# A delta rule whose inverse starts from 8x8 blocks inverted on VectorE

### What is the reference?

```python
def chunked_gated_delta_rule(q, k, v, g, beta):      # 6 heads, 8 chunks of 64 tokens
    ...
    lower = jnp.where(strict, jnp.einsum("nbhcd,nbhed->nbhce", kb, k) * decay, 0.0)
    a_mat = lower + jnp.eye(CHUNK, dtype=lower.dtype)
    rhs = jnp.concatenate([vb, kb * jnp.exp(gc)[..., None]], axis=-1)
    sol = lax.linalg.triangular_solve(a_mat, rhs, left_side=True, lower=True, unit_diagonal=True)
    u, w = sol[..., :dv], sol[..., dv:]
    ...

def reference(x, mem, ...):                          # h = x (512 x 2048)
    u = rms_norm(h, norm_mix[l])
    p = u @ w_in[l]
    ...                                              # forgetting attention, memory attention
    o_gdn = gated_deltanet(gqkv, gz, ga, gb, ...)    # calls chunked_gated_delta_rule
    ...
    h = h + mix @ w_out[l]
    gate, up = jnp.split(rms_norm(h, norm_ffn[l]) @ w_gate_up[l], 2, axis=-1)
    h = h + (jax.nn.silu(gate) * up) @ w_down[l]
```

### What was edited?

The function `const_array` drops three couplings and gains four masks. In visit 6, VectorE extracts the 8x8 diagonal blocks of all chunks and turns them so that one block lies on one partition; in visit 7 it inverts them by substitution, row by row; in visit 8 it writes them back as block-diagonal 64x64 matrices and transposes these. TensorE's levels 1 and 2 (visits 7 to 10) are gone; levels 3 to 5 keep their visits. The small product `at_ps`, which stood behind level 1's first step, is now alone in visit 7.

```diff
--- before.py
+++ after.py
@@ -186,6 +186,10 @@
 assert len(EARLY_AT) == len(EARLY_PLACES)
 BLOCK_OF = {u: i for i, b in enumerate(BLOCKS) for u in b}
 
+BASE = 8
+LEVEL0 = 3
+N_LEVELS = 6 - LEVEL0
+
 CONST = {}
 
 
@@ -202,7 +206,12 @@
         "neg_u": np.where(r <= c, 0.0, MASKED),
     }
 
-    for l in range(6):
+    parts["base_neg"] = np.where((r // BASE == c // BASE) & (r % BASE > c % BASE), -1.0, 0.0)
+    parts["base_eye"] = np.repeat(np.eye(BASE).reshape(1, -1), P, 0)
+    parts["base_block"] = t[:, None] % 4 == np.arange(4)[None, :]
+    parts["base_half"] = t[:, None] // 32 % 2 == np.arange(2)[None, :]
+
+    for l in range(LEVEL0, 6):
         s = 1 << l
         parts[f"pair{l}"] = (r // (2 * s) == c // (2 * s)) & (r % (2 * s) >= s) & (c % (2 * s) < s)
     at = 0
@@ -316,6 +325,9 @@
         coup = work[:, 3072:4096].rearrange("p (l c j) -> p l c j", l=2, c=NCH)
         m_t = work[:, 3072:4096].rearrange("p (a c j) -> p a c j", a=2, c=NCH)
         inv = work[:, 4096:5120].rearrange("p (w c j) -> p w c j", w=2, c=NCH)
+        base_in = work[:, 4608:5120].rearrange("p (c h s j) -> p c h s j", c=NCH, h=2, s=4)
+        base_flat = [work[:, 4096 + 256 * i:4352 + 256 * i] for i in range(2)]
+        base_l, base_t, base_prod = (work[:, 4608 + 64 * i:4672 + 64 * i].rearrange("p (j i) -> p j i", j=BASE) for i in range(3))
         yb = work[:, 5120:5632].rearrange("p (c j) -> p c j", c=NCH)
         dec = b_sb = yb
         lt = work[:, 5632:6144].rearrange("p (c j) -> p c j", c=NCH)
@@ -892,25 +904,26 @@
                                                    v2[:, c].rearrange("p a t -> p (a t)"), K["ident"])
                     last.then_inc(sem("v_turned"), 1)
                 l, second = level(v)
-                if 1 <= l <= 5 and not second:
-                    pe.wait_ge(sem("coup_ready"), 5 * p + l)
-                    if l == 1:
+                done = N_LEVELS * p + l - LEVEL0
+                if v == 7:
+
+                    pe.wait_ge(sem("v_scaled"), p + 1)
+                    for a in range(2):
+                        last = mm(at_ps[rows[a], :], k2[:, NCH - 1, a], q2[:, a], start=True, stop=True)
+                    last.then_inc(sem("at_ready"), 1)
+                if LEVEL0 <= l <= 5 and not second:
+                    pe.wait_ge(sem("coup_ready"), done + 1)
+                    if l == LEVEL0:
                         pe.wait_ge(sem("inv0_turned"), p + 1)
                     else:
-                        pe.wait_ge(sem("inv_updated"), 5 * p + l - 1)
+                        pe.wait_ge(sem("inv_updated"), done)
                     for c in range(NCH):
                         for s in rows:
                             last = mm(y_ps[s, 64 * c:64 * c + 64], coup[s, (l - 1) % 2, c], inv[s, 0, c], start=True, stop=True)
                     last.then_inc(sem("y_ready"), 1)
-                    if l == 1:
-
-                        pe.wait_ge(sem("v_scaled"), p + 1)
-                        for a in range(2):
-                            last = mm(at_ps[rows[a], :], k2[:, NCH - 1, a], q2[:, a], start=True, stop=True)
-                        last.then_inc(sem("at_ready"), 1)
-                if 1 <= l <= 5 and second:
-                    pe.wait_ge(sem("y_copied"), 5 * p + l)
-                    if l == 1:
+                if LEVEL0 <= l <= 5 and second:
+                    pe.wait_ge(sem("y_copied"), done + 1)
+                    if l == LEVEL0:
 
                         pe.wait_ge(sem("at_scaled"), p + 1)
                     for c in range(NCH):
@@ -921,7 +934,7 @@
                 if v in B_AT:
                     c = B_AT.index(v)
                     if c == NCH - 1:
-                        pe.wait_ge(sem("inv_updated"), 5 * p + 5)
+                        pe.wait_ge(sem("inv_updated"), N_LEVELS * (p + 1))
                         pe.wait_ge(sem("at_scaled"), p + 1)
                         for s in rows:
                             last = mm(b_ps[s, :], inv[s, 1, c], a_sb[s, :], start=True, stop=True)
@@ -1243,8 +1256,8 @@
                     act.wait_ge(sem("k_silu"), h + 1)
                     fn(q_sq2, q2, ACT.Square, scale=HD * EPS ** 0.5)
                 l, second = level(v)
-                if 1 <= l <= 5 and not second:
-                    act.wait_ge(sem("y_ready"), 5 * p + l)
+                if LEVEL0 <= l <= 5 and not second:
+                    act.wait_ge(sem("y_ready"), N_LEVELS * p + l - LEVEL0 + 1)
                     fn(yb.rearrange("p c j -> p (c j)"), y_ps, ACT.Copy).then_inc(sem("y_copied"), 1)
                 if v == 8:
 
@@ -1507,6 +1520,35 @@
                 flat = [inv[:, w].rearrange("p c j -> p (c j)") for w in range(2)]
                 return nc.vector.transpose(flat[0], flat[1])
 
+            def base_blocks():
+
+                wide = K["base_neg"].unsqueeze(1).to_broadcast([P, NCH, CHUNK])
+                link(tt(base_in.rearrange("p c h s j -> p c (h s j)"), lt, wide, ALU.mult))
+                link(tt(base_flat[0].rearrange("p (j c s) -> p c s j", j=BASE, c=NCH), base_in[:, :, 0], base_in[:, :, 1], ALU.add))
+                link(nc.vector.transpose(base_flat[1], base_flat[0]))
+                link(nc.vector.tensor_reduce(base_l, base_flat[1].rearrange("p (j s i) -> p j i s", j=BASE, s=4), AX.X, ALU.add))
+
+            def base_inverse():
+
+                link(copy(base_t.rearrange("p j i -> p (j i)"), K["base_eye"]))
+                link(copy(base_t[:, 0, 1:2], base_l[:, 0, 1:2]))
+                for i in range(2, BASE):
+                    link(tt(base_prod[:, 0:i, 0:i], base_t[:, 0:i, 0:i],
+                            base_l[:, 0:i, i].unsqueeze(1).to_broadcast([P, i, i]), ALU.mult))
+                    link(nc.vector.tensor_reduce(base_t[:, 0:i, i], base_prod[:, 0:i, 0:i], AX.X, ALU.add))
+
+            def base_return():
+
+                link(tt(base_flat[0].rearrange("p (j s i) -> p j s i", j=BASE, s=4),
+                        base_t.unsqueeze(2).to_broadcast([P, BASE, 4, BASE]),
+                        K["base_block"].unsqueeze(1).unsqueeze(3).to_broadcast([P, BASE, 4, BASE]), ALU.mult))
+                link(nc.vector.transpose(base_flat[1], base_flat[0]))
+                for h in range(2):
+                    last = ts(base_in[:, :, h], base_flat[1].rearrange("p (j c s) -> p c s j", j=BASE, c=NCH),
+                              K["base_half"][:, h:h + 1], None, ALU.mult)
+                link(last)
+                return inv_turn()
+
             def conv(n, h, v):
 
                 p, a = divmod(h, 2)
@@ -1559,9 +1601,7 @@
                     dve.wait_ge(sem("decay"), p + 1)
                     tt(lt, gram, dec, ALU.mult).then_inc(sem("lt_ready"), 1)
                     dve.wait_ge(sem("lt_ready"), p + 1)
-                    link(tt(inv[:, 1], lt, wide(K["pair0"]), ALU.mult))
-                    link(tt(inv[:, 1], wide(K["ident64"]), inv[:, 1], ALU.subtract))
-                    inv_turn().then_inc(sem("inv0_turned"), 1)
+                    base_blocks()
                     dve.wait_ge(sem("v_turned"), p + 1)
                     for i in (1, 0):
                         cs = slice(4 * i, 4 * i + 4)
@@ -1575,9 +1615,12 @@
                     dve.wait_ge(sem("at_ready"), p + 1)
                     dve.wait_ge(sem("qg_exp"), p + 1)
                     tt(a_sb, at_ps, dqk, ALU.mult).then_inc(sem("at_scaled"), 1)
+                    base_inverse()
+                if v == 8:
+                    base_return().then_inc(sem("inv0_turned"), 1)
                 l, second = level(v)
-                if 1 <= l <= 5 and second:
-                    dve.wait_ge(sem("xy_ready"), 5 * p + l)
+                if LEVEL0 <= l <= 5 and second:
+                    dve.wait_ge(sem("xy_ready"), N_LEVELS * p + l - LEVEL0 + 1)
                     x = part(inv[:, 1], l, False)
                     xy = xy_ps.rearrange("p (c g j) -> p c g j", c=NCH, j=1 << l)
                     last = tt(x, x, xy, ALU.subtract)
@@ -1600,7 +1643,7 @@
                         last.then_inc(sem("q_new"), 1)
                 if v == 17:
 
-                    dve.wait_ge(sem("inv_updated"), 5 * p + 5)
+                    dve.wait_ge(sem("inv_updated"), N_LEVELS * (p + 1))
                     tt(inv[:, 0], inv[:, 1], bcl(kdf[:, p], CHUNK), ALU.mult).then_inc(sem("inv_scaled"), 1)
                 if v == 19:
                     dve.wait_ge(sem("m_ready"), p + 1)
@@ -1766,14 +1809,13 @@
                     tt(qs, q2, gq_row, ALU.mult).then_inc(sem("qg_ready"), 1)
                     pool.wait_ge(sem("lt_ready"), p + 1)
                     if p > 0:
-                        pool.wait_ge(sem("y_ready"), 5 * p)
-                    couple(p, 1)
-                    couple(p, 2)
-                if v in (8, 10, 12):
-                    l = v // 2 - 1
-
-                    pool.wait_ge(sem("y_ready"), 5 * p + l - 2)
-                    couple(p, l)
+                        pool.wait_ge(sem("y_ready"), N_LEVELS * p)
```

(6 more changed lines are left out.)

### What did one profiled run look like?

How to read it: one execution, slowest core, us unless ns; L and a number is a source line. 1 busy time by engine, 2 the same in 40 slices (tenths; PEclk the granted TensorE clock), 3 DMA queues, 4 the chain that set the end, 5 groups by cost and what they waited for, 6 DMA issues and landing times.

```text
span 929.9 us, 11999 instructions; the slowest of 8 cores (924.7 to 929.9 us)
## 1 busy us (share of the span) xinstructions
PE 795.8 (86%) x5022; PEld 496.3 (53%) x5022; DVE 328.3 (35%) x563; ACT 265.5 (29%) x441; POOL 62.0 (7%) x85
## 2 busy tenths in 40 slices
PE   5989999999999999999999889997667666666656
PEld 4767899888887888776785543332111111111111
DVE  4577766665745466635556121000000000000000
ACT  6665557535624434432333110100000000000000
POOL 3301100000201000200101000000000000000000
PEclk9999999999999999999999698999999999999999
DMA  9933766777433425132359999999999999999996
GB/s 270 332 90 122 193 207 205 245 232 249 127 102 112 123 68 150 47 125 91 93 159 322 339 339 326 341 340 333 331 343 338 341 334 336 337 337 338 342 333 231
DMA packets 42390, 223.76 MB, mean 241 GB/s; under 512 B 5675, under 2 KB 6059, under 8 KB 23393
## 3 DMA queue, kind: packets, MB, share of 16 engines
q1 hardware_dynamic: 38912, 218.65, 71.5%
q10 hardware_dynamic: 3425, 4.36, 2.0%
HBM read 222.42 MB, written 0.56 MB: 240 GB/s over the span
## 4 chain that ended last, share of the span: by engine, by line
PE 56%; DMA 34%; DVE 7%; ACT 2%; issue 1%; SPq 0%; ACTq 0%; DVEq 0%
PE psum L629 11%; DMA w_raw<-in_w_down 11%; PE psum L642 10%; PE psum L630 10%; PE psum L631 10%; DMA w_raw<-in_w_gate_up 7%; DMA out_raw<-in_w_gate_up 4%; DMA split_raw<-in_w_gate_up 4%; DMA big_raw<-in_w_gate_up 4%; DMA own_raw<-in_w_down 3%; PE psum L919 2%; PE psum L903 2%; DMA tokens<-in_x_t 2%; PE psum L648 1%; PE psum L647 1%
## 5 line engine op out<-in xcount | busy, mean ns | idle before, releaser
L629 PE MATMUL psum<-x_hl,w_hi 128*128 128x512 f32 x384 | 160.6, 418 | 13.0 <-DVE x_hl L1396 10.0
L630 PE MATMUL psum<-x_hl,w_hi 128*128 128x512 f32 x384 | 152.0, 396 | 0.0
L1065 ACT ACTIVATE w_hi<-w_raw 128x1024 fp32r<-128x1024 f32 (+1 forms) x128 | 117.9, 922 | 90.7 <-PE psum L648 45.1
L1390 DVE TENSOR_TENSOR w_lo<-w_raw,w_hi 128x1024 fp32r<-128x1024 f32 x88 | 107.3, 1223 | 48.2 <-ACT w_hi L1065 47.4
L1710 DVE TENSOR_TENSOR act_prod<-psum,work 128x256 f32<-128x256 f32 x11 | 4.7, 425 | 328.3 <-ACT work L1370 328.3
L629 PEld LDWEIGHTS psum<-x_hl,w_hi 128*128 128x128 f32 x384 | 72.9, 190 | 33.6 <-issue 16.0
L631 PE MATMUL psum<-x_hl,w_lo 128*128 128x512 f32 x224 | 89.0, 398 | 0.0
L1365 ACT ACTIVATE work<-psum,small 128x512 f32<-128x512 f32 x11 | 7.6, 689 | 272.6 <-PE psum L642 272.6
L630 PEld LDWEIGHTS psum<-x_hl,w_hi 128*128 128x128 f32 x384 | 73.2, 191 | 11.5
L642 PE MATMUL psum<-big_raw,work 128*64 128x512 f32 x232 | 56.6, 617 | 22.8 <-DMA big_raw<-in_w_gate_up 22.8
L631 PE MATMUL psum<-x_hl,w_hi 128*128 128x512 f32 x160 | 62.6, 391 | 0.0
(11 more groups left out here) (312 smaller groups left out, 1111.3 us busy)
## 6 DMA issues: line engine op xcount, KB each, us to landing
w_raw<-in_w_proj SPq DMA_DIRECT2D x108, 512.0 KB, 4.7
big_raw<-in_w_gate_up SPq DMA_DIRECT2D x29, 1024.0 KB, 33.3
big_raw<-in_w_down SPq DMA_DIRECT2D x19, 1024.0 KB, 33.9
tokens<-in_w_gate_up SPq DMA_DIRECT2D x17, 1024.0 KB, 33.4
split_raw<-in_w_gate_up SPq DMA_DIRECT2D x12, 1024.0 KB, 31.2
extra_raw<-in_w_gate_up SPq DMA_DIRECT2D x10, 1024.0 KB, 33.4
big_raw<-in_w_out SPq DMA_DIRECT2D x8, 1024.0 KB, 15.7
w_raw<-in_w_gate_up SPq DMA_DIRECT2D x8, 1024.0 KB, 32.6
```

The lines of the kernel that those rows point to most:

```text
L629: mm(dst, ahi, bhi, start=first, stop=False)
L630: mm(dst, ahi, blo, start=False, stop=False)
L1065: fn(split_slots(u)[0], raw_unit(u), ACT.Copy).then_inc(hi_done, 1)
L1390: tt(lo, raw_unit(u), hi.bitcast(F32), ALU.subtract).then_inc(lo_done, 1)
```

### What were the times without the change?

| what | value |
|---|---|
| time, median of 3 runs | 932.19 us (931.96 to 933.68) |
| the profiled execution | 931.71 us, span of its slowest core 929.9 us, the other cores 924.7 to 929.7 us |
| busy, share of the span | TensorE 86%, VectorE 35%, ScalarE 29%, GpSimd 7% |
| TensorE busy, 250 to 275 us and 386 to 410 us | 25.00 of 25 us, 23.85 of 24 us |
| VectorE busy, 372 to 386 us and 386 to 410 us | 12.66 of 14 us, 9.49 of 24 us |
| start to start of two projection matmuls, 128x512, near 376 us | 0.23 us |
| DMA share, 500 to 510, 510 to 558, 558 to 620, 620 to 930 us | 1.02, 0.99, 1.00, 0.98 |
| granted TensorE clock, 366 to 500 us, 510 to 558 us | 1.00, 0.82 |

### What did the forecast say?

The prediction took TensorE to bound the projection stage and the weight stream to bound from about 480 us. Gains of 4.9 + 3.0 = 7.9 us bring 932.2 to about 924.3 us; the range is 921.0 to 929.0.

### Faster or slower?

Change in run time: -0.51%.

The changed kernel takes 927.34 us (median of 4 runs, 927.08 to 928.84) against 932.72 us of the kernel before on the same chip: 5.4 us less, ratio 0.9949 with a 95% interval of 0.9936 to 0.9962, so 3.5 to 6.0 us. Forecast were 924.3 us and 7.9 us. The profiled execution has spans of 919.6 to 925.2 us on the eight cores.

What follows compares the result with a forecast made beforehand.

Steps and rivals of the forecast that it cites:

- The step price: Projection stage, second pair: each removed TensorE step costs 1.28 us, four cost 5.1 us.
- The first pair's term: First pair of heads, projection stage: about 4.9 us gained, since longer projection units hide VectorE's new work.
- The second pair's term: Second pair of heads, projection stage: 3.0 us gained, with TensorE waiting 1.3 us for VectorE's chain.
- The extraction of the 8x8 blocks: VectorE's chain: it takes as long as the three full-width operations that it replaces.
- The substitution: VectorE's chain, after the row with 64 columns: fourteen small linked operations, 2.8 us together.
- the way back to 64x64 matrices: End of VectorE's chain: product 0.42, transpose about 0.4, two scalings at 0.3, full turn 0.71; put at 2.3 us.
- The small operations: VectorE's chain: fourteen linked operations at about 0.2 us each; at 0.7 us each the kernel would take 938 us.
- The failed step: Third pair, under the output projection: its gain lies beside a full weight stream and is counted as nothing.
- the two mis-sized chain terms: Projection stage: the forecast gains of the first pair, 4.9 us, and of the second pair, 3.0 us.

### Why was the prediction right, and where it was too high?

**The cause of the gain.** The kernel became 5.4 us faster (932.72 to 927.34) because TensorE, which has no time to spare in the projection stage, drops four level steps in each of the first two pairs of heads. The stretch from a pair's Gram products (keys times keys, where its chain begins) to its level 5 (the last doubling of the inverse) shrank from 34.24 to 30.22 us in the first pair and from 31.31 to 29.16 in the second, 6.2 us together; the last projection matmul came at 485.0 in place of 491.0 us, and the weight stream, which fills the DMA engines from there to the end, started that much sooner. Two runs show it from both sides: with the change in the first two pairs alone the kernel takes 0.9926 of before (a second time, on another chip, 0.9936), with the change in the third pair alone 1.0030.

**The step price was right.** Forecast was 1.28 us for each TensorE step, from the spacing of two visits (the places in TensorE's program where a step stands between projection matmuls). In the first pair 4.0 us were gained and 0.65 us of new waiting stand beside them, 4.7 together where four steps at 1.28 make 5.1. Three of the steps gave about 1.26 us each. The missing 0.4 lie in visit 7: the small product stays there, and of the 1.55 us between two projection matmuls 0.67 are left, so that 0.88 went.

**The first pair's term was too large: 4.9 forecast, 4.0 measured.** The prediction held that the longer projection units hide VectorE's new work. They hide nearly all of it; TensorE waits 0.65 us for the turned inverse. With the substitution left out (and the scaling put first) the pair took 29.55 us, 0.67 less: that is the wait.

**The second pair's term was too large: 3.0 forecast, 2.15 measured.** That VectorE's serial chain sets this pair was right. Its length was 0.7 us short, from three sizes in the main. The extraction of the 8x8 blocks was taken to cost what the three operations it replaces cost. Its sum of two strided halves took 0.72 us and its reduction to 64 columns 0.60, and the scaling of the values started 0.4 us later. The substitution took 3.1 in place of 2.8 us, and the way back to 64x64 matrices 2.5 in place of 2.3 (the operations that the prediction lists for it add up to 2.1; its two scalings took 0.83 together in place of 0.6). The scaling and the product ahead of the substitution took 0.2 us less than the prediction's sum has for them. Level 3 then started 0.15 us behind the chain's end, which the prediction had at nothing. The small operations themselves were sized well: 0.15 to 0.27 us each for 1 to 49 columns. TensorE was to wait 1.3 us ahead of level 3, and on a core whose clock held it waited 1.51. The Trainium skill, page "VectorE: DVE Perf Modes", section "The TRN2 errata — SBUF-src ops pay a fixed extra latency per instruction", says that such operations pay a fixed latency each whatever their width. The trace agrees: a product of 49 columns from SBUF takes 0.27 us and one of 256 columns 0.43, so five times the columns cost 1.6 times the time.

**The failed step: the third pair "counted as nothing".** The prediction reasoned that the third pair runs under the output projection beside a full stream, so that nothing there counts. It does count, against the change. Where four level steps kept TensorE busy, it now waits 3.2 to 4.8 us for VectorE's substitution and the way back. Its granted clock is then at half (1.2 in place of 2.4 GHz) for longer: 25.2 to 30.3 us of the stage from the third pair's Gram products to the residual sum (where the output projection's result is added) in the four profiles with the third pair changed as it stands here, 11.9 to 19.4 in four with it unchanged (means of eight cores). At half the clock a level step takes 1.97 in place of 1.15 us, and the stage became longer with less work in it, 66.5 in place of 64.2 us on average. Up to the first step of level 5 the removed steps and the new waits balance, 30.3 us with both; the 2.3 us lie behind it, over work that the change doesn't touch. With matmuls that nobody reads in TensorE's waits the time at half the clock fell to 10.1 us, and this last part from 35.0 to 32.8. The longer stage then holds back the places that the weight stream needs. Over 88 core records the DMA rate from 540 to 575 us, around the residual sum, is 332 to 340 GB/s in the mean as long as that sum comes within 74.5 us of the last projection matmul, and 309 and less beyond; the time from there to the core's end is 432 us within this distance and 435 to 441 beyond. The kernel before stayed within 73.7 us on all cores in its first profile, though not in its second (76.4 and 76.6 on two cores); the changed kernel was at 75.7 to 76.0 us on four. On one chip the whole change took 924.2 us, the change without its third pair 920.8.

In the comparison that was forecast, 6.2 us were gained in the first two pairs and 5.4 arrived (3.5 to 6.0 by the interval). If the rest is the third pair's loss, that is between 0.2 and 2.7 us there; the two profiles, from the last projection matmul to the end, have 2.0 us in the mean of the cores. The other runs put it at 2.8 us (third pair alone, 0.7 to 4.9) and 3.5 us (difference of medians on one chip). Its sign is shown, its size only roughly. Of the 2.5 us by which the gain fell short, 1.7 lie in the two mis-sized chain terms and by the medians 0.8 in the third pair. All three err the same way, so no error hid another; the range was wide enough to hold them.

The Trainium skill, page "TensorE: Matmul & The Clock Gate", section "What's actually happening", says that a gate passes half of the clock's pulses to an idle array and releases them once it is busy. By this rule, the clock of the stage has to rise when TensorE's waits are filled. The runs agree: with such matmuls in the waits it rose from 0.80 to 0.91. That kernel was 10 us slower all the same, since the first part of the filling took 7.5 us where 2.4 were to be filled and the second some 12 where 3.2 to 4.8 were, and the stage's length is what the stream sees.

### What carries over to other kernels?

A step moved from the bounding engine to an idle one pays only where the bounding engine has other work in its place. Under the projection it had, and the change paid; under the output projection it had not, and the same change cost. Price the receiving engine's chain operation by operation, with strided sums and reductions at more than their width says, and look where its end meets the other engine: a wait in the middle of the chain hid the slow clock behind it, a wait at its end did not. "The stream is full" does not make the stage beside it free: ask how long that stage may take until the stream has no free place left (here 74.5 us behind the last projection matmul, when the kernel before already needed 71), and whether the change makes it longer. Less work on TensorE is not yet a shorter stage.

### What was not expected of the hardware?

- The same wait, 1.99 us for the same result, was followed by six matmuls at half the clock on three of the first six cores and by none on the other three; it cost 1.5 us or nothing. Waits of 0.65 us at the same place, in the six profiles of kernels with the first pair changed and the old order, were followed by full clock on all 48 cores.
- A product of 512 columns on VectorE with both inputs in SBUF took 0.69 us alone and 1.33 to 1.69 us while GpSimd ran couplings that read the same memory. The Trainium skill, page "SBUF — State Buffer", section "SBUF: two separate sides", says that GpSimd and a VectorE operation with two SBUF inputs share a port pair, which one of them holds for its whole instruction. The trace agrees with such a delay, which doesn't fall on VectorE each time: in the third pair of the changed kernel the same product took 0.72 us with GpSimd busy beside it, the sum of 256 columns behind it 1.58 us where it takes 0.64 to 0.73 in the other pairs, and GpSimd's two couplings 3.21 us against 2.54 in the first pair.
- Matmuls of 128x512 that all write to the same 64 partitions of a PSUM bank took 0.42 us a record at a granted clock of 1.00, those of the output projection, which alternate between the two halves, 0.24. Whether the halves are the reason was not tested.
